# Differential attention: where the first softmax's reciprocal enters

## The diff under test

The first softmax's exponentials stay unscaled. The second's factor becomes lambda x (sum of the first) / (sum of the second), so the mixed rows are those of before times the first sum. The norm gets the reciprocal of that sum instead: the sum of squares is multiplied by it twice before the root is taken, and the root once after, so the epsilon keeps its weight. In each head two scalings over 128x128 and 128x256 go, and one small product takes a third operand; each half of four heads gets three products over 128x8.

```diff
                 w.wait_ge(*at("lam", i))
-                e.tensor_scalar(r[:, 2:4], r[:, 2:4], lam[:, 2:3], None, mult).then_inc(*mark("recip_lam", i, h))
+                e.scalar_tensor_tensor(r[:, 2:4], r[:, 2:4], lam[:, 2:3], stats2[:, 32 + 4 * h:34 + 4 * h], mult, mult).then_inc(*mark("recip_lam", i, h))
                 w.wait_ge(*at("recip_lam", i, h))
                 for t in range(TT):
-                    e.tensor_scalar(blocks(e0, t), blocks(e0, t), r[:, t:t + 1], None, mult).then_inc(*mark("da_scaled", i, h, t))
-                    w.wait_ge(*at("da_scaled", i, h, t))
                     step = e.scalar_tensor_tensor(blocks(e0, t), blocks(e1_, t), r[:, 2 + t:3 + t], blocks(e0, t), mult, add)
                 step.then_inc(*mark("da_mixed", i, h))
 
             def sub_norm(part):
                 ss = da_squares[a][part]
                 w.wait_ge(*at("da_square", i, part, 1))
-                e.tensor_reduce(ss, view(da_sq, 0, [[P, 8], [1, P]]), AX.X, add).then_inc(*mark("da_sums", i, part))
+                e.tensor_reduce(ss, view(da_sq, 0, [[P, 8], [1, P]]), AX.X, add).then_inc(*mark("da_squares", i, part))
+                first = view(recips, 16 * part, [[1, TT], [4, 4]])
+                by_tile = ss.rearrange("p (t h) -> p t h", t=TT)
+                w.wait_ge(*at("da_squares", i, part))
+                e.tensor_tensor(by_tile, by_tile, first, mult).then_inc(*mark("da_scaled", i, part))
+                w.wait_ge(*at("da_scaled", i, part))
+                e.tensor_tensor(by_tile, by_tile, first, mult).then_inc(*mark("da_sums", i, part))
                 yield
                 w.wait_ge(*at("root", f"da{i}.{part}"))
+                e.tensor_tensor(by_tile, by_tile, first, mult).then_inc(*mark("da_root", i, part))
+                w.wait_ge(*at("da_root", i, part))
                 for t in range(TT):
                     e.tensor_tensor(view(da_o, t * D + part * 512, [[P, 4], [1, P]]), view(bank(2 * t + part), 0, [[P, 4], [1, P]]),
                                     view(ss, 4 * t, [[1, 4], [0, P]]), mult).then_inc(*mark("da_normed", i, part, t))
```

More of the change, by code:

```diff
@@ L90 @@
                       "cmp_less_max", "cmp_steps", "cmp_normed", "nsa_natural", "nsa_q", "nsa_k", "nsa_gated"),
-    "vector_differential": ("lam_steps", "lam_sums", "lam", "sub_gain", "da_sums", "da_normed", "recip_lam", "da_scaled"),
+    "vector_differential": ("lam_steps", "lam_sums", "lam", "sub_gain", "da_squares", "da_root", "da_sums", "da_normed", "recip_lam", "da_scaled"),
     "vector_forgetting": ("wf_hi", "wf_split", "forget_z", "log_forget", "fox_decay", "recip"),
```

## The computation

```python
def diff_attention(h, w_in, lam, subln_g, w_out, rel_bias, lam_init):
    ...
        s = jnp.einsum('bqhcd,bkhcd->bhcqk', qb, k).astype(jnp.float32) * scale + bias[None]
        pr = masked_softmax(s, mask)
        a = pr[:, :, 0] - lam_full * pr[:, :, 1]
        return jnp.einsum('bhqk,bkhe->bqhe', a.astype(v.dtype), v)
    ...
    o = rmsnorm(o, subln_g) * (1.0 - lam_init)
    return o.reshape(B, S, D_MODEL) @ w_out
```

## The kernel as it stood

| what | value |
| --- | --- |
| median of three runs | 2312.76 us (2309.37 to 2314.35) |
| the profiled execution | 2316.49 us, span 2314.7 us |
| busy over the span | TensorE 95%, VectorE 60%, ScalarE 49%, GpSimd 6% |
| 949 to 976 us, score loop of the first differential layer | TensorE busy 21.00 us, VectorE 24.73 us, ScalarE 18.09 us; granted clock 0.77 |
| 976 to 984 us, its tail | TensorE 6.40 us, VectorE 4.78 us; granted clock 0.50 |
| 988 to 997 us, output projection | TensorE 9.00 us; granted clock 1.00 |
| 16 score products of TensorE from 949.96 us on | 4.77 us |
| 8 score products of TensorE from 966.04 us on | 1.35 us |

### Its profile

One profiled execution on the slowest core, in us unless ns is written; L12 is line 12 of the kernel. 1 busy time (PEld: TensorE's weight loads), 2 busy tenths in 40 slices (PEclk: granted clock), 3 DMA queues, 4 the chain that ended last, 5 costly groups with the idle time before them and its releaser, 6 DMA issues.

```text
span 2314.7 us, 28199 instructions
## 1 busy us (share of the span) xinstructions
PE 2204.8 (95%) x11528; PEld 1816.6 (78%) x11528; DVE 1394.2 (60%) x1972; ACT 1126.1 (49%) x1657; POOL 140.6 (6%) x252
## 2 busy tenths in 40 slices
PE   6789999999899999899999989999989999989998
PEld 4467777878668888788889878888878887978887
DVE  4765445355557465776656757665566665577654
ACT  6464434254555345464435555444555444446443
POOL 2100000002100000000020000003000000000000
PEclk9799999999999999899999999999999999989999
DMA  9755445353325555245556305554625554625553
GB/s 347 184 179 167 146 160 172 104 182 121 127 73 162 185 197 188 95 147 194 186 181 205 114 5 165 193 188 170 200 79 172 192 184 167 216 70 173 193 188 109
DMA packets 222234, 375.03 MB, mean 162 GB/s; under 512 B 6970, under 2 KB 144490, under 8 KB 221978
## 3 DMA queue, kind: packets, MB, share of 16 engines
q1 hardware_dynamic: 216218, 354.56, 46.7%
q0 software_dynamic: 5888, 18.67, 3.0%
HBM read 370.03 MB, written 3.15 MB: 161 GB/s over the span
## 4 chain that ended last, share of the span: by engine, by line
PE 61%; DVE 5%; ACT 3%; issue 1%; POOL 0%; DVEq 0%; POOLq 0%; ACTq 0%
PE psum L478 60%; DVE raw_split L1913 1%; DVE work L2297 1%; ACT work L1636 1%; PE psum L552 0%; ACT square_out L1636 0%; ACT hi L1273 0%; ACT hcols_split L1353 0%; ACT work L1826 0%; ACT square_out L1293 0%; PE psum L957 0%; DVE square_out L2297 0%; DVE work L2356 0%; DVE square_out L2446 0%; PE psum L1179 0%
## 5 line engine op out<-in xcount | busy, mean ns | idle before, releaser
L1913 DVE TENSOR_TENSOR raw_split<-raw,hi 128x2048 fp32r<-128x2048 f32 x336 | 765.0, 2290 | 364.6 <-ACT hi L1273 363.7
L478 PE MATMUL psum<-hcols_split,hi 128*128 128x512 f32 (+1 forms) x2848 | 804.2, 355 | 5.8 <-DVE hcols_split L1967 5.7
L1273 ACT ACTIVATE hi<-raw 128x2048 fp32r<-128x2048 f32 x336 | 638.4, 1914 | 350.6 <-PE psum L478 249.8
L478 PE MATMUL psum<-hcols_split,raw_split 128*128 128x256 f32 (+1 forms) x2064 | 608.4, 295 | 0.0
L478 PE MATMUL psum<-hi,work_split 128*128 128x512 f32 x1856 | 577.1, 390 | 1.0 <-ACT mods L1308 1.0
L478 PEld LDWEIGHTS psum<-hcols_split,hi 128*128 128x128 f32 x2848 | 503.9, 191 | 89.2 <-issue 6.8
L478 PEld LDWEIGHTS psum<-hi,work_split 128*128 128x128 f32 x1856 | 348.4, 188 | 74.3 <-ACT mods L1308 1.4
L478 PEld LDWEIGHTS psum<-hcols_split,raw_split 128*128 128x128 f32 x2064 | 393.4, 191 | 10.1
L478 PE MATMUL psum<-raw_split,work_split 128*128 128x512 f32 x928 | 361.2, 389 | 0.0
L478 PE MATMUL psum<-hi,hcols_split 128*128 128x512 f32 (+1 forms) x960 | 299.9, 390 | 17.3 <-DVE hcols_split L1986 5.5
L478 PEld LDWEIGHTS psum<-hi,hcols_split 128*128 128x128 f32 x960 | 181.1, 191 | 57.6 <-issue 18.2
(11 more groups left out here) (306 smaller groups left out, 1639.1 us busy)
## 6 DMA issues: line engine op xcount, KB each, us to landing
raw<-in_mlp_w SPq DMA_DIRECT2D x128, 1024.0 KB, 5.2
raw<-in_w_ada SPq DMA_DIRECT2D x48, 1024.0 KB, 6.3
raw<-in_w_mlp_in SPq DMA_DIRECT2D x32, 1024.0 KB, 5.5
raw<-in_w_mlp_out SPq DMA_DIRECT2D x32, 1024.0 KB, 4.9
raw<-in_da_w_in SPq DMA_DIRECT2D x24, 1024.0 KB, 5.3
raw<-in_ple_gate_w SPq DMA_DIRECT2D x16, 1024.0 KB, 4.9
raw<-in_fox_w_in SPq DMA_DIRECT2D x12, 1024.0 KB, 5.4
raw<-in_nsa_w_in SPq DMA_DIRECT2D x10, 1024.0 KB, 5.4
```

The lines of the kernel that those rows point to most:

```text
L478: return e.matmul(out_, lhs, rhs, start=start, stop=stop, skip_group_check=True)
L1273: act(hi[c % HI_SLOTS][:, :], raw[c % RAW_SLOTS][:, :], ACT.Copy).then_inc(*mark("chunk_hi", c))
L1913: e.tensor_tensor(twin(r), r, h.bitcast(F32), subtract).then_inc(*mark("chunk_lo", c))
```

## Measured

The edit hardly moved the run time (-0.26%).

The changed kernel took 2309.84 us (median of 20 runs, 2307.1 to 2312.11) against 2314.76 us of the kernel before, timed 20 times as well (2309.37 to 2320.82). The ratio is 0.9974, interval 0.9968 to 0.998. On the 2312.76 us that stand ahead of the prediction that is 0.0026 × 2312.76 = 6.0 us less (4.6 to 7.4), or 2306.7 us. The profiled execution took 2311.55 us, its span 2309.7 us.

A forecast was written before the change was run, and what follows sets the result against it. TensorE bounds most of the kernel, but VectorE the differential layers' score loop. From 2312.76 us, 7.7 us saved in two loops, the norm nearly cancelling, perhaps one or two us more from the clock: 2304.5 us, range 2300 to 2309.5.

The forecast's parts named there:

- VectorE sets the pace there: Score loop of the two differential layers: VectorE's instructions stand back to back, 3.35 us a head, so work shed is on the path.
- What a head saves: Each head of the score loop: two scalings of together 0.70 us go, the three-operand product costs 0.06 us more; 0.64 us stay.
- the step that failed: Score loop: TensorE's wait of 0.80 us a head covers the saving, so six mixes save 3.8 us a layer, 7.7 us in two.
- The longer norm chain: Norm of each half: three added small products cost some 0.7 us, nearly cancelled for the first half by the shortened seventh mix.
- A steadier clock: TensorE: may also hold its clock where it had fallen, one or two us more.
- The way to no gain: Score loop: clock stays at half, TensorE's pace near 3.35 us a head, norm adds 0.7 us a layer: 2314 us; within 0.2% 0.19.

## Looking back

### Why the prediction was right, and where it was too high

The main cause of the faster time is VectorE's lighter score loop in the two differential layers. With the loop's part of the change alone (the two scalings gone, no products added in the norm) the kernel stood at 0.9978 of the time before (0.9969 to 0.9988), with the norm's part alone (the products added, the scalings kept) at 1.0012 (1.0002 to 1.0022), with both at 0.9974 (0.9968 to 0.998). The prediction said that VectorE sets the pace there and that what it sheds lies on the path; that held for the heads that TensorE computes at full clock, and in part for the others.

**What a head saves.** The prediction took 0.70 us for the two scalings, and gave 0.06 us of it back for the small product that takes a third operand. Where nothing else waits, a head went from 3.35 to 2.63 us, 0.72 us less: the product with three operands takes 0.22 us, the one with two took 0.23. This term was a little too small.

**How much of it arrives: the step that failed.** The prediction let six heads save in full, 3.8 us a layer, because TensorE "waits in this loop, 0.80 us a head". That wait was read from one head late in the loop, where TensorE had its full clock. For the first heads it runs at half clock: three transposes take 0.85 us there and 0.49 later, and in the kernel before it waited 0.40 us and 0.20 us in that part, less than the 0.64 a head that was to be saved. Once VectorE was faster, TensorE set the pace for these heads: VectorE waited 1.45 us for one head's scores, and that head took 4.17 us; over that loop VectorE waited 2.9 us for scores, 0.7 before. In the profiled execution the loop became 1.65 us shorter in the first layer (22.47 to 20.82 us) and 2.18 in the second (22.22 to 20.04), together half of the 7.7 us forecast.

That this is TensorE's work, and not ScalarE or the start of the loop, was shown by lightening that work. With the score and value products in one pass instead of full fp32 VectorE waited 0.5 us for scores in each loop, and the change took 3.59 us from the loop in each layer (21.59 to 18.00 us), though the granted clock was only 0.52 to 0.57. That the clock decides how much is lost fits the run with the loop's part alone, whose loop has the same instructions as that of the whole change: the clock was 0.82 instead of 0.67 and 0.74, and the loop took 18.88 and 18.70 us, about 3.5 us less than before. The clock itself was not set by any run.

**The longer norm chain.** The prediction held that the three small products added to the norm nearly cancel, since a shortened mix stands ahead of them. In the first layer TensorE waited 0.50 us for the first half's normed rows, 0.44 before; the run with the loop's part and without the products came out no different from the whole change within its interval (2309.31 us against 2309.84). That step held, as far as these runs can tell.

**A steadier clock.** The prediction spoke of one or two us more from TensorE holding its clock; its number goes 0.6 us beyond the 7.7 us of the loops, and no row gave the term. The clock is the part that single profiles can't give. From the first score maximum to the end of the output projection the first layer took 2.50 us less, the second 0.12; behind the second loop TensorE was longer at half clock than before (granted clock 0.82 from the eighth head's scores to the next block's transposes, 0.86 before). And 2.9 us came from the 377 us between the two layers, which hold no changed instruction; with the loop's part alone that stretch took 377.18 us against 377.17 before. At the same mean clock, known to three digits, most of the gain remains: 17 of the 31 executions of the kernel before in the experiments had a mean granted clock of 0.976 and took 2314.12 us on average, six of the 20 with the change had the same and took 2309.42, 4.7 us less.

**The sum.** Forecast 8.3 us and 2304.5 us; measured 6.0 us by the ratio (4.6 to 7.4), 2306.7 us on the same base, and 2309.84 us as the median of its own runs. The direction was right, and that VectorE's work in the loop is worth time; too large was the term of the loop, six full heads a layer. The way to no gain that the prediction named, half clock in the loop, took part of the gain and not all: it lasted for the first heads and not for the loop. Its price was too low, too: it put TensorE's pace at half clock near 3.35 us a head, from the scores and the transposes, and left out the value products (six took 1.65 us at half clock, 0.94 at full); in the profile after, TensorE's transposes of one head start 4.22 and 3.81 us behind those of the head before. That only part of the gain was lost rests on how long the half clock lasted, which the prediction had not worked out: in that it had luck. The profiled executions lie on both sides of the 6.0 us. To the end of the output projection the two layers together took 2.6 us less with the change, and 7.1 us less with the loop's part alone, where the clock was higher. With one-pass products the change was worth 6.4 us in all, so it isn't shown that the lost part of the loop's saving is what the whole time fell short by. How the 6.0 us divide, over many executions, between the loop and the clock behind it stays open: only the profiled executions show the clock of a stretch.

### What to carry to other kernels

A wait of TensorE in one row of a loop is slack only at the clock of that row; read the granted clock along the whole loop, and price the heads at half clock apart. When work is taken from the engine that sets the pace, work out the next engine's pace at both clocks: here 2.63 us a head of VectorE against 3.81 to 4.22 us of TensorE at half clock. A difference of a few us between two profiles has to be looked for in the changed stretch first; a like amount can come from a stretch that holds no change.

### What the runs showed of the hardware

The same instructions of the loop ran at a mean granted clock of 0.67, 0.74 and 0.82, and took 20.82, 20.04 and 18.88 us. The Trainium skill, "TensorE: Matmul & The Clock Gate", Part 1, states that the unit which gates the clock (HAM) has only two settings, and that the number of matmuls at the lower one (cold-MMs) at a kernel's start varies from run to run: "the same kernel measures 6, 11, or 14 cold-MMs depending on the HAM phase at kernel start". The transposes at 0.85 and 0.49 us agree with two settings, and the three mean clocks show such a variation in the middle of a kernel.

Unexpected was that a busy TensorE stayed at half: in the loop of the kernel after it had no recorded wait between 955.34 and 966.50 us and was busy 8.78 of the 8.86 us from 955.34 to 964.20, yet the granted clock there was 0.50 and rose only then. The work was score products, value products and transposes in full fp32. Why the clock did not rise earlier stays open.

A third operand cost VectorE nothing on a tile of 128x2: 0.22 us with three, 0.23 us with two.
